# Dense matmuls with unread results at TensorE's waits, in the mixer and the attention of a streaming encoder trunk

### What is the reference?

```python
def even_mixer(u, pos, s0, conv0, past_ckv, past_kr, w_in, ...):
    proj = u @ w_in
    qkv, conv_new = causal_conv(conv0, proj[..., :GDN_QKV], conv_w)
    ...
    q = l2_norm(q) * (GDN_DK ** -0.5)
    k = l2_norm(k)
    o, s_new = gated_delta(q, k, v, beta, g, s0)          # scan over chunks of 64 tokens
    o_gdn = rms_norm(o, norm_w) * jax.nn.silu(z)
    cq = rms_norm(proj[..., OFF_QA:OFF_KVA], q_norm)
    qh = cq @ w_q_b                                       # then rope on part of it
    ckv = rms_norm(...); kr = rope(...)
    kv = keys_ckv @ w_kv_b
    o_mla = mla_attend(q_nope, q_rope, pos, k_nope, k_rope, v, k_pos)   # softmax attention
    return jnp.concatenate([o_gdn, o_mla], axis=-1) @ w_out, ...

def gdn_chunk_step(s0, inp):                              # one chunk
    decay, lower = ...                                    # from k k^T, beta and the gates
    sol = triangular_solve(lower + I, rhs)
    u = sol_v - sol_k @ s0
    o = gam * (q @ s0) + ((q @ k^T) * decay) @ u
    s_new = exp(g_end) * s0 + (exp(g_end - G) * k)^T @ u
```

### What was edited?

A helper issues `count` matmuls of 128x128 weights against 512 columns, both fp32r and both read from the high part of a weight block that is already in its slot. They write a bank of the accumulator memory whose contents are not read afterwards. They raise no semaphore. In all, 22 + 5 x 18 + 5 x 3 + 12 + 20 + 20 + 14 + 10 x 3 = 223 such matmuls are added. Two waits are added on TensorE ahead of them (`s_wlo` in the norms, `s_kr` at 1 in the attention).

```diff
+    def keep_warm(pe, bank_, count):
+
+        w = w_hi[:, first["mla"] % NS, :]
+        for _ in range(count):
+            pe.matmul(ps[:, bank_, :], w[:, 0:P], w[:, P:P + 512], start=True, stop=True)
...
@@ norms_tensor: after the sums of squares
+        pe.wait_ge(s_wlo, g_mla + 1)
+        keep_warm(pe, 7, 22)
         pe.wait_ge(s_rn, 1)
         for j in range(10):
...
@@ gdn_tensor, gram: after the transposes
                 m.then_inc(s_g1[w], 1)
+            keep_warm(pe, 7, 18)
...
@@ gdn_tensor: in each level from 1 to 5
                 if c is not None:
                     chunk_output(pe, c)
+                if len(blocks) == 1:
+                    keep_warm(pe, 1, 3)
...
     def scan_tensor(pe):
+        keep_warm(pe, 1, 3)
         chunk_state(pe, 8)
+        keep_warm(pe, 1, 3)
         chunk_output(pe, 8)
+        keep_warm(pe, 1, 6)
...
@@ onorm_tensor: after the sums of squares
             m.then_inc(s_nss, 1)
+        keep_warm(pe, 7, 20)
         pe.wait_ge(s_rn, 2)
...
     def mla_tensor(pe):
+        keep_warm(pe, 0, 20)
         pe.wait_ge(s_cl, 3)
...
             mm.then_inc(s_rp, 1)
+        pe.wait_ge(s_kr, 1)
+        keep_warm(pe, 0, 14)
         pe.wait_ge(s_kr, 3)
         for n in range(NU + 2):
...
                           start=False, stop=True).then_inc(s_sc, 1)
+            if n < 10:
+                keep_warm(pe, 6, 3)
             if 2 <= n:
```

### Where does the old version spend its time?

One profiled execution on the slowest core, in us unless ns is written; L12 is line 12 of the kernel. 1 busy time (PEld: TensorE's weight loads), 2 busy tenths in 40 slices (PEclk: granted clock), 3 DMA queues, 4 the chain that ended last, 5 costly groups with the idle time before them and its releaser, 6 DMA issues.

```text
span 2643.7 us, 40939 instructions
## 1 busy us (share of the span) xinstructions
PE 2484.7 (94%) x18002; PEld 2374.7 (90%) x18002; DVE 1466.4 (55%) x2370; ACT 704.7 (27%) x940; POOL 142.1 (5%) x215
## 2 busy tenths in 40 slices
PE   6999999997778789999999999999989999999996
PEld 6999999895678657899999999999979999999996
DVE  4777764762654333687366387677757445323323
ACT  3211211534111332521121242222145333111112
POOL 2000000200000000200000020000000001000001
PEclk9999999998787668999999999999989999999998
DMA  6445542130000001254344234334315221222221
GB/s 273 160 168 186 185 166 78 67 89 23 1 1 1 28 15 72 79 178 163 108 142 159 82 131 172 122 125 152 146 62 157 63 88 65 90 74 92 80 69 48
DMA packets 55873, 275.09 MB, mean 104 GB/s; under 512 B 7216, under 2 KB 17008, under 8 KB 33040
## 3 DMA queue, kind: packets, MB, share of 16 engines
q1 hardware_dynamic: 38304, 177.43, 19.5%
q0 software_dynamic: 15952, 91.73, 10.0%
q10 hardware_dynamic: 1440, 3.32, 0.3%
HBM read 259.13 MB, written 13.32 MB: 103 GB/s over the span
## 4 chain that ended last, share of the span: by engine, by line
PE 67%; DVE 5%; ACT 1%; issue 1%; DMA 0%; POOL 0%; SPq 0%; DVEq 0%; ACTq 0%
PE ps L271 48%; PE ps L278 4%; PE ps L489 2%; PE ps L472 1%; PE ps L1054 1%; DVE x L591 1%; PE ps L1431 1%; PE ps L1063 1%; PE ps L1430 1%; PE ps L1241 1%; PE ps L1256 1%; PE ps L1067 1%; PE ps L1247 1%; PE ps L2147 1%; PE ps L2136 0%
## 5 line engine op out<-in xcount | busy, mean ns | idle before, releaser
L271 PE MATMUL ps<-u_hi,w_hi 128*128 128x288 f32 x3040 | 646.1, 294 | 2.5 <-DVE w_lo L263 1.6
L271 PE MATMUL ps<-u_lo,w_hi 128*128 128x288 f32 x3040 | 644.5, 294 | 0.0
L271 PE MATMUL ps<-u_hi,w_lo 128*128 128x288 f32 x3040 | 644.5, 294 | 0.0
L263 DVE TENSOR_TENSOR w_lo<-w_raw,w_hi 128x2048 fp32r<-128x2048 f32 (+3 forms) x184 | 360.5, 1960 | 392.4 <-ACT w_hi L255 388.3
L255 ACT ACTIVATE w_hi<-w_raw 128x2048 fp32r<-128x2048 f32 (+3 forms) x184 | 303.4, 1649 | 888.5 <-DMA w_raw<-in_w_in 420.9
L271 PEld LDWEIGHTS ps<-u_hi,w_hi 128*128 128x128 f32 x3040 | 486.8, 188 | 3.4 <-DVE w_lo L263 1.8
L271 PEld LDWEIGHTS ps<-u_lo,w_hi 128*128 128x128 f32 x3040 | 486.5, 188 | 0.0
L271 PEld LDWEIGHTS ps<-u_hi,w_lo 128*128 128x128 f32 x3040 | 486.4, 188 | 0.0
L613 DVE SCALAR_TENSOR_TENSOR ada_out<-ada_w,c_act 128x1024 f32<-128x1024 f32 x272 | 317.0, 1220 | 28.8 <-DMA ada_w<-in_w_ada 26.8
L271 PE MATMUL ps<-h_lo,w_hi 128*128 128x288 f32 x1392 | 291.5, 294 | 0.0
L271 PE MATMUL ps<-h_hi,w_hi 128*128 128x288 f32 x1296 | 279.1, 297 | 0.0
(11 more groups left out here) (378 smaller groups left out, 2663.7 us busy)
## 6 DMA issues: line engine op xcount, KB each, us to landing
w_raw<-in_w_in SPq DMA_DIRECT2D x88, 1024.0 KB, 4.8
ada_w<-in_w_ada POOLq DMA_DIRECT2D x64, 1024.0 KB, 5.0
w_raw<-in_w_out SPq DMA_DIRECT2D x32, 768.0 KB, 4.3
w_raw<-in_w_out SPq DMA_DIRECT2D x32, 640.0 KB, 3.9
w_raw<-in_w_mix_in SPq DMA_DIRECT2D x10, 1024.0 KB, 4.8
ada_w<-in_w_ada SPq DMA_DIRECT2D x8, 1024.0 KB, 26.0
output_matrices<-wm_new POOLq DMA_DIRECT2D x8, 576.0 KB, 3.2
wm<-output_matrices POOLq DMA_DIRECT2D x8, 576.0 KB, 4.4
```

What stands on the lines that cost most here:

```text
L263: dve.tensor_tensor(w_lo[:, g % NS, 0:WIDTH[g]], w_raw[:, g % NS, 0:WIDTH[g]], w_hi[:, g % NS, 0:WIDTH[g]].bitcast(F32), ALU.subtract).the ...
L271: m = pe.matmul(out[:, a, :], w, mv[:, a, :], start=start and n_ == 0, stop=stop and n_ == 2)
```

### How long did it take before?

| | |
|---|---|
| time, median of three runs | 2652.18 us |
| the profiled execution | 2645.32 us |
| its span | 2643.7 us |
| mean granted TensorE clock | 0.948 of full |
| busy PE, PEld | 2484.7 us (94%), 2374.7 us (90%) |
| busy DVE, ACT, POOL | 1466.4 us (55%), 704.7 us (27%), 142.1 us (5%) |
| the chain that ended last | PE 67%, DVE 5%, ACT 1% |

### Did it help?

Change in run time: -0.88%.

The changed kernel takes 2635.1 us (median of 7 runs, 2617.16 to 2638.75), the kernel before 2652.18 (7 runs beside them, 2647.7 to 2659.95): a ratio of 0.9912, interval 0.9891 to 0.9933. Timed again later, it gave 0.9912 once more (0.9883 to 0.994, 12 runs).

A forecast was written before the change was run, and what follows sets the result against it. The prediction took the mixer to be held back by TensorE's half clock, even where busy. Its savings made about 61 us; expecting some stages to miss, it took 52 off 2652: 2600 us, between 2578 and 2632 in 8 cases of 10.

The forecast's parts named there:

- the last block's levels and scan: Last block of the mixer: 60 us at half clock go by 81 against 128 matmuls to about 40, so 20 saved.
- the strongest way to a slower end: Three matmuls per level and unit too few, clock stays 0.50, added ones overrun gaps: about 2670 us; slower by over 0.2%: 0.07.
- The norm broadcast: Mixer's norms: with the clock held, the broadcast halves from 19.56 us, saving about 9.
- Gram stages: Five gram stages and the first products behind them, partly bound by VectorE: about 15 us saved, an estimate.
- Output norm and projections: Output norm and query projection, behind the last block: about 8 us saved, an estimate.
- Attention: Its 45 us at 0.50 shrink by up to 20, less 7 of added matmuls and the VectorE and ScalarE chain: 8 to 10.

### Why was the prediction wrong?

The forecast was 2600 us, 52 below the kernel before, with 2578 as the lowest and 2632 as the highest of the range. Measured were 2635.1 us, 17 below. The direction was right; one large term had the wrong sign, three were too large, and one was too small.

**The main cause: the clock did not come back in the last block.** The forecast counted 20 us there: 60 us at half clock would become 40, with three dense matmuls added per level, priced at 0.7 us. In the profile the granted clock stayed at 0.50 from 840 to 885 us with TensorE busy nearly all the time; a level of the triangular solve grew from 10.3 to 11.9 us, and the stretch from 58.3 to 68.8, a loss of 10.6. That is a swing of 30.6 us, where the whole forecast missed by 35. With the 27 matmuls that were added in this stretch left out, and the rest of the change kept, the stretch took 58.3 again. With six per level in place of three, the clock came back during the second level, the stretch took 47.9 us and the kernel 1.6% less than before (ratio 0.9839, 0.9787 to 0.9892). So the idea holds and the dose was short. Three sometimes do: in one profiled execution with the same code in that place, the clock came back during the second level and the stretch took 44.4 us; that kernel also had a different norm broadcast ahead of it, and whether that helped is not shown. Of 19 executions of the changed kernel two have a mean clock of 0.976 and 0.980 and are the shortest of their series; the other 17 lie at 0.966 to 0.971; that the two held the clock in the last block is inferred from that. The failed step is the 20 us counted for the last block's levels and scan. What it failed on had been named as the strongest way to a slower end (three are too few and the added ones take twice as long), but it was treated as something that befalls the whole kernel, and was given little weight (7% for a slower kernel), where it befell one stage and not the others. Even with the clock back the term was too large: 58.3 became 44.4 at best, since the first level and part of the second run at 1.2 GHz until it returns. Two errors inside the term about cancel. It left out the price that it named, 27 matmuls at 0.23 us, an estimate of 6.2 us. And it scaled by counts of unlike products, 81 against 128, where a level's own products took 5.66 us at full clock (with twelve per level) against 10.33 before.

**The norm broadcast: 9 us forecast, 2.4 measured, and 0.3 in a second profile.** The 22 added matmuls filled the wait ahead of it, as forecast, but the broadcast itself let the clock fall again: 0.85 in its first window, 0.50 in the next. It works with 10 of the 128 rows of the array. With the same matmuls over all 128 rows, 118 of them zero, and the 22 still ahead of them, the clock was 1.00 throughout and the broadcasts took 9.97 us in place of 17.2; that is one execution. Whether few rows or columns are also why the clock falls in the last block, with products of mostly 64 rows or 64 columns, was not tried. A clock restored in a gap is not kept by whatever stands behind the gap. The Trainium skill, "TensorE: Matmul & The Clock Gate", section "What's actually happening", says that the chip sets this clock "based on how busy the PE has been recently". Here busy time alone does not tell it: TensorE was busy for 15.00 of 15 us in the last block and granted 0.50.

**Gram stages (the products at the head of each block, which feed VectorE): about 15 forecast; blocks 0 to 3 gave 8.0 and the last block's gram nothing.** The clock did come back, and the first product behind a gap went from 2.07 to 1.16 us. But block 2 had run its gram at full clock before and ran a part of it at half after (one group of eight matmuls took 1.06 us before and 1.91 after), so from its gram to the next 13.28 us became 13.41. And behind the added matmuls TensorE still waited for VectorE (0.93 us in block 0), so VectorE, not TensorE, sets when the first product starts; the added matmuls only fill that wait.

**Output norm and projections: 8 forecast, 3.5 measured.** The second group of 20 added matmuls, ahead of the projections, ran for a part at half clock, took 7.04 us and overran a wait that had been 4.76 us long.

**Attention: 8 to 10 forecast, 12.2 measured.** The three matmuls per unit were enough there: 35 instructions in 15 us became 60, at 1.00. Added alone to the kernel before, the attention's matmuls gave the same stage time (70.9 against 83.3 us) and a ratio of 0.9948 (0.9914 to 0.9982). The forecast had 20 less the added 7, and then took off 3 to 5 more for the chain through VectorE and ScalarE. That last part did not come: in the part of the stage that had run at 0.50, which went from 46.2 to 34.7 us, TensorE's idle time fell from 4.4 to 3.0 us.

**The sum.** In the one execution where the clock held in the broadcast and, from the second level on, in the last block, the mixer took 359.3 us against 410.1, 51 less: the size that was forecast for the whole change belongs to a kernel that holds the clock in both places. The changed one held it in neither in its two profiles.

### What carries over to other kernels?

A filler that restores TensorE's clock pays in an idle gap, where it costs nothing, and only if the work behind keeps the clock; on an engine that is already busy it is a bet on the clock, and loses its own length when the clock stays low. Judge each stage by its granted clock and not by its busy share, look at more than one execution, and try the dose both ways before keeping it: here three per level cost 10.6 us, six gained 10.4 and twelve cost 1.1. Where a broadcast uses few rows, feeding the idle rows zeros can keep a clock that was high before it, at no added matmul; here the filler stood ahead of it, and without the filler it was not tried.

### What did the hardware show that was not expected?

The same feed-forward work has two paces at a granted clock of 1.00. In the kernel before, 66 us of it hold 510 TensorE instructions, and in the changed kernel, ahead of any change, 497:

```profile
132.00:198.00 66.00, 66.00 (x510) 66.00 (x509) 47.19 (x66) 12.51 (x11) 2.64 (x5) 1.00 0.49 168
...
2310.00:2376.00 66.00, 66.00 (x497) 66.00 (x496) 21.10 (x29) 10.89 (x9) 0.00 (x0) 1.00 0.22 75
```

```profile
132.00:198.00 66.00, 66.00 (x497) 66.00 (x496) 44.96 (x62) 13.10 (x11) 2.65 (x5) 1.00 0.47 158
...
2310.00:2376.00 66.00, 66.00 (x510) 66.00 (x510) 19.66 (x27) 11.73 (x9) 0.00 (x0) 1.00 0.24 80
```

The first fence is the kernel before, the second the kernel after. The paces differ by 2.6% and change places late in the program, with busy time at 66.00 in all four. The mixer began 8.2 us later in the profile after for no other reason that the trace shows, so stage times were compared here and not spans; what causes the two paces was not tried.

The clock can also differ between executions of one program on one core: 17 executions of the changed kernel with a mean of 0.966 to 0.971 and two with 0.976 and 0.980.
